# The convolved input's projection as one token chunk, turned by VectorE and DRAM, with the convolution fifteen tiles later

### Which function is being tuned?

```python
(r_q, r_k, r_v, a_cq, a_ckv, a_kpe, l_x, l_v, l_o, l_i, l_f, c_q, z) = _split_cols(x @ w_in, IN_SPLITS)
...
xc = jax.nn.silu(_causal_conv(l_x, ml_conv_w, ml_conv_b))     # y[t] = sum_k w[k] * l_x[t - 3 + k] + bias
xc_h = xc.reshape(b, s, MLSTM_HEADS, HEAD_DIM)
lq = jnp.einsum('bshd,hde->bhse', xc_h, ml_w_q)
lk = jnp.einsum('bshd,hde->bhse', xc_h, ml_w_k)
...
memo = _merge(_mem_attention(c_q, mem, w_mem_kv))
...
y = jnp.concatenate([ret, mla, mls, memo], axis=-1) * jax.nn.silu(z)
return _layernorm(DEEPNORM_ALPHA * x + y @ w_out, ln_g, ln_b)
```

### What does the change do?

`lx` becomes one tok chunk of 512 columns and 16 tiles. VectorE transposes it in squares of 32 x 32 straight from PSUM into the buffer `probT` (step of tile 52), the sync engine stores that to DRAM after pair 30 and loads it back with the squares exchanged into `prob` after pair 33, and ScalarE copies it from there into `LX` (steps of tiles 62 and 63). Before, ScalarE copied one half of each feat accumulator (`part`) and VectorE added the other (`joined`). The convolution's eight steps on VectorE go from tiles 49 to 60 to tiles 64 to 75, SiLU from 65 and 66 to 78 and 79, and `ml_fold` on ScalarE from 77 to 80. Some start-up semaphores are merged.

```diff
-CHUNKS = [("memv", W, "tok"), ("memk", W, "tok"), *_halves("lx", "cq"),
+CHUNKS = [("memv", W, "tok"), ("memk", W, "tok"), ("lx", W, "tok"), *_halves("cq"),
...
-        (44, "part", "lx", 0), (52, "part", "lx", 1),
+        (62, "lx", 0), (63, "lx", 1),
...
-        (65, "silu_conv", 0), (66, "silu_conv", 1), (62, "cq", 0), (70, "cq", 1), (84, "akv", 0), (85, "akv", 1),
-        (77, "ml_fold", 0), (95, "ml_q", 0), (96, "ml_q", 1),
+        (78, "silu_conv", 0), (79, "silu_conv", 1), (62, "cq", 0), (70, "cq", 1), (84, "akv", 0), (85, "akv", 1),
+        (80, "ml_fold", 0), (95, "ml_q", 0), (96, "ml_q", 1),
...
-    _put(DVE_AT, (49, 50, 51, 52, 55, 57, 59, 60)[_j], "conv", _j)
+    _put(DVE_AT, (64, 65, 66, 67, 68, 70, 73, 75)[_j], "conv", _j)
...
-        (36, "turn", "memk"), (211, "turn", "z3"), (228, "turn", "z2"), (45, "joined", "lx", 0), (53, "joined", "lx", 1),
+        (36, "turn", "memk"), (211, "turn", "z3"), (228, "turn", "z2"), (52, "turn", "lx"),
...
-READ_FROM_ACC = ("memk", "z3", "z2")
+READ_FROM_ACC = ("lx", "memk", "z3", "z2")
...
+TURN_OUT_AT = {30: "lx", 47: "mem0", 53: "mem1", 23: "memk", 59: "c", ...
+TURN_IN_AT = {33: "lx", 50: "mem0", 56: "mem1", 26: "memk", 61: "c", ...
...
+        squares["lx"], turn_to["lx"] = (x[:, :, :].rearrange("p a n -> p (a n)") for x in (probT, prob))
...
+                def lx_(i):
+                    wait_turned(act, l, "lx")
+                    act.activation(LX[:, :, PAD + i * P:PAD + (i + 1) * P].rearrange("p j (a r) -> p j a r", a=4),
+                                   turned_tokens("lx", i), ACT.Copy).then_inc(lx_copied.sem, 1)
...
-                    if name == "lx0" and k % 2 == 0:
-                        pe.wait_ge(x_lo.sem, x_lo.at(l, k + 1))
+                    if name == "lx" and k % 2 == 0:
+                        pe.wait_ge(x_lo.sem, x_lo.at(l, k // 2))
...
-                        dve.memset(LX[:, :, 0:PAD], 0.0).then_inc(lx_pad.sem, 1)
-                        dve.wait_ge(lx_pad.sem, lx_pad.at(l, 0))
-                    if s in (0, 4):
-                        wait_joined(dve, l, "lx", s // 4)
+                        link(dve.memset(LX[:, :, 0:PAD], 0.0))
+                        dve.wait_ge(lx_copied.sem, lx_copied.at(l, 1))
```

More of the change, by code:

```diff
@@ L233 @@
     _put(DVE_AT, _s, *_step)
-TURNS = ("c", "cell", "rq", "rk", "ret", "rot", "mla0", "mla1", "memk", "z3", "z2", "mem0", "mem1")
+TURNS = ("lx", "c", "cell", "rq", "rk", "ret", "rot", "mla0", "mla1", "memk", "z3", "z2", "mem0", "mem1")
 TURN_COLS = {n: 6 * P if n == "rot" or n[:3] == "mla" else 4 * SEQ for n in TURNS}
-READ_FROM_ACC = ("memk", "z3", "z2")
-TURN_OUT_AT = {47: "mem0", 53: "mem1", 23: "memk", 59: "c", 74: "rot", 77: "cell", 81: "rq", 89: "mla0", 92: "rk", 95: "mla1",
+READ_FROM_ACC = ("lx", "memk", "z3", "z2")
+TURN_OUT_AT = {30: "lx", 47: "mem0", 53: "mem1", 23: "memk", 59: "c", 74: "rot", 77: "cell", 81: "rq", 89: "mla0", 92: "rk", 95: "mla1",
                110: "z3", 112: "ret", 118: "z2"}
-TURN_IN_AT = {50: "mem0", 56: "mem1", 26: "memk", 61: "c", 76: "rot", 79: "cell", 83: "rq", 92: "mla0", 95: "rk", 98: "mla1",
+TURN_IN_AT = {33: "lx", 50: "mem0", 56: "mem1", 26: "memk", 61: "c", 76: "rot", 79: "cell", 83: "rq", 92: "mla0", 95: "rk", 98: "mla1",
               113: "z3", 115: "ret", 121: "z2"}
@@ L477, in build_trunk @@
         acc_read = [signal(f"acc_read{p}", 0, before=2) for p in range(2)]
-        joined, lo_part = signal("joined", 6), signal("lo_part", 6)
+        joined, lo_part = signal("joined", 4), signal("lo_part", 4)
+        lx_copied = signal("lx_copied", 2)
         kq_split = signal("kq_split", 4)
@@ L492, in build_trunk @@
         angles, tables = signal("angles", 0), signal("tables", 0)
-        filled, ready = signal("filled", 0), signal("ready", 0)
+        ready = signal("ready", 0)
         cols_in = signal("cols_in", 1, step=16)
@@ L503, in build_trunk @@
         conv_done, xc_done = signal("conv_done", 1), signal("xc_done", 2)
-        lx_pad = signal("lx_pad", 1)
         sq_done, var_done, rms_done = signal("sq_done", 2), signal("var_done", 2), signal("rms_done", 2)
@@ L513, in build_trunk @@
         max_done, exp_done, prob_done = signal("max_done", 8), signal("exp_done", 4), signal("prob_done", 8)
-        qr_done, kr_zero = signal("qr_done", 2), signal("kr_zero", 0)
+        qr_done = signal("qr_done", 2)
         cell_var, cell_pow = signal("cell_var", 1), signal("cell_pow", 1)
@@ L605, in A @@
             return acc[:, acc_turn(l, CI[name])[1], i, :]
-        JOINED = [("lx", 0), ("lx", 1), ("cq", 0), ("cq", 1), ("z1_", 0), ("z1_", 1)]
+        JOINED = [("cq", 0), ("cq", 1), ("z1_", 0), ("z1_", 1)]
         def wait_joined(eng, l, name, q):
@@ L612, in sums @@
         def sums(name, q):
-            if name == "lx":
-                return LX[:, 2 * q:2 * q + 2, PAD:PAD + SEQ]
             if name[0] == "z":
@@ L781, in _ @@
         def _(pool):
-            pool.wait_ge(ready.sem, 1)
+            pool.wait_ge(ready.sem, 2)
             def root(dst, src, n):
@@ L811, in _ @@
                 load_mem(act, q)
-            act.wait_ge(ready.sem, 1)
+            act.wait_ge(ready.sem, 2)
             act.activation(warm[:, :], half[:, 0:1], ACT.Copy)
@@ L1040, in _ @@
                 steps = {"m_hi": m_hi, "normalise": normalise, "rotary": rotary, "x_hi": x_hi_, "y_hi": y_hi_, "memk": hi_of("memk"), "wukv": hi_of("wukv"), "ckvT": hi_of("ckvT"), "wuq": hi_of("wuq"), "cqT": hi_of("cqT"),
-                         "cq": hi_of("cq"), "part": part_, "mem_exp": mem_exp, "mem_pT": hi_of("mem_pT"),
+                         "cq": hi_of("cq"), "lx": lx_, "part": part_, "mem_exp": mem_exp, "mem_pT": hi_of("mem_pT"),
                          "mla_exp": mla_exp, "silu_conv": silu_conv, "akv": akv, "aq": aq,
@@ L1081, in _ @@
             pe.sem_inc(tile_used.sem, RING)
-            pe.wait_ge(filled.sem, 1)
+            pe.wait_ge(ready.sem, 1)
             for _ in range(9):
@@ L1233, in mla_scores @@
                         pe.wait_ge(rotary_turned.sem, rotary_turned.at(l, 1))
-                        pe.wait_ge(kr_zero.sem, 1)
+                        pe.wait_ge(ready.sem, 3)
                         stand_alone(pe)
@@ L1396, in _ @@
         def _(dve):
-            dve.memset(tmp[:, 0:P], 1.0).then_inc(filled.sem, 1)
+            dve.memset(tmp[:, 0:P], 1.0).then_inc(ready.sem, 1)
             dve.memset(half[:, :], -0.5).then_inc(ready.sem, 1)
             dve.memset(krT[ROT:P, 0, :], 0.0)
-            dve.memset(krT[0:ROT, 1, :], 0.0).then_inc(kr_zero.sem, 1)
+            dve.memset(krT[0:ROT, 1, :], 0.0).then_inc(ready.sem, 1)
             for p in range(2):
@@ L1973, in stream_columns @@
         return r(OUTCOL[c], w)
-    if name[:2] in ("lx", "cq"):
+    if name[:2] == "cq":
         return r(COL[name[:2]] + int(name[2]) * FEAT, FEAT)
```

### What did one profiled run look like?

How to read it: one execution, slowest core, us unless ns; L and a number is a source line. 1 busy time by engine, 2 the same in 40 slices (tenths; PEclk the granted TensorE clock), 3 DMA queues, 4 the chain that set the end, 5 groups by cost and what they waited for, 6 DMA issues and landing times.

```text
span 891.0 us, 13209 instructions
## 1 busy us (share of the span) xinstructions
PE 884.9 (99%) x4548; PEld 759.8 (85%) x4548; DVE 661.6 (74%) x1312; ACT 490.7 (55%) x914; POOL 18.0 (2%) x18
## 2 busy tenths in 40 slices
PE   9999999999999999999999999999999999999997
PEld 8888998888888888888888889888888888888896
DVE  6869697877685677766668887968778747689865
ACT  6655775545555346544476556746354653575551
POOL 0000000000000000000000000000000001000001
PEclk9999999999999999999999999999999999999999
DMA  9796498447778687665665966875485865976932
GB/s 358 276 340 201 144 268 271 153 139 226 234 232 287 212 244 254 209 190 191 191 192 187 310 227 171 282 248 158 145 268 177 287 197 154 286 228 230 339 98 94
DMA packets 69650, 198.19 MB, mean 222 GB/s; under 512 B 8136, under 2 KB 21712, under 8 KB 68944
## 3 DMA queue, kind: packets, MB, share of 16 engines
q1 hardware_dynamic: 69008, 196.31, 67.8%
q10 hardware_dynamic: 576, 1.05, 0.4%
HBM read 182.38 MB, written 14.95 MB: 221 GB/s over the span
## 4 chain that ended last, share of the span: by engine, by line
PE 98%; issue 1%; DMA 0%; ACT 0%; POOL 0%; DVE 0%; POOLq 0%; ACTq 0%; DVEq 0%
PE acc L1335 24%; PE acc L1336 24%; PE acc L1339 24%; PE acc L1350 10%; PE acc L1356 5%; PE work L1102 1%; PE work L1101 1%; PE work L1100 1%; PE work L1240 1%; PE work L1239 1%; PE work L1095 1%; DMA B<-in_mem_t 0%; PE work L1262 0%; PE work L1251 0%; PE work L1179 0%
## 5 line engine op out<-in xcount | busy, mean ns | idle before, releaser
L1059 ACT ACTIVATE hi<-raw 128x512 fp32r<-128x512 f32 (+2 forms) x607 | 358.1, 605 | 317.1 <-PE acc L1339 255.5
L1422 DVE TENSOR_TENSOR lo<-raw,hi 128x512 fp32r<-128x512 f32 (+2 forms) x607 | 388.7, 657 | 174.5 <-ACT hi L1059 165.4
L1335 PE MATMUL acc<-hi,xx 128*128 128x512 f32 (+2 forms) x768 | 285.9, 375 | 0.0
L1336 PE MATMUL acc<-hi,xx 128*128 128x512 f32 (+2 forms) x768 | 283.6, 372 | 0.0
L1339 PE MATMUL acc<-lo,xx 128*128 128x512 f32 (+2 forms) x768 | 223.0, 372 | 0.0
L1335 PEld LDWEIGHTS acc<-hi,xx 128*128 128x128 f32 x768 | 144.6, 188 | 23.6
L1336 PEld LDWEIGHTS acc<-hi,xx 128*128 128x128 f32 x768 | 144.7, 188 | 23.5
L1339 PEld LDWEIGHTS acc<-lo,xx 128*128 128x128 f32 x768 | 140.4, 188 | 24.6
L1350 PE MATMUL acc<-xx,hi 128*128 128x512 f32 x384 | 96.1, 392 | 0.0
L1350 PEld LDWEIGHTS acc<-xx,hi 128*128 128x128 f32 x384 | 69.3, 189 | 12.6
L1356 PEld LDWEIGHTS acc<-xx,lo 128*128 128x128 f32 x384 | 52.4, 190 | 3.7
(11 more groups left out here) (348 smaller groups left out, 972.7 us busy)
## 6 DMA issues: line engine op xcount, KB each, us to landing
raw<-in_w SPq DMA_DIRECT2D x263, 512.0 KB, 4.3
B<-turn SPq DMA_DIRECT2D x80, 128.0 KB, 4.5
raw<-in_w SPq DMA_DIRECT2D x26, 256.0 KB, 2.7
turn<-B SPq DMA_DIRECT2D x12, 512.0 KB, 5.8
raw<-in_w SPq DMA_DIRECT2D x16, 328.0 KB, 3.3
turn<-Y SPq DMA_DIRECT2D x8, 512.0 KB, 5.6
Y<-in_wuq SPq DMA_DIRECT2D x2, 1152.0 KB, 8.6
Y<-in_x_t SPq DMA_DIRECT2D x4, 512.0 KB, 8.7
```

Source lines behind the costliest of these rows:

```text
L1059: act.activation(place(l, t, hi), raw[:, s, (t % 2) * w:(t % 2 + 1) * w], ACT.Copy)\
L1335: pe.matmul(o, ah[:, q], hi[:, s, 0:w], start=k == 0, stop=False, skip_group_check=name == "memv")
L1336: pe.matmul(o, al[:, q], hi[:, s, 0:w], start=False, stop=False, skip_group_check=name == "memv")
L1422: dve.tensor_tensor(place(l, t, lo), raw[:, s, (t % 2) * w:(t % 2 + 1) * w], place(l, t, hi).bitcast(F32), ALU.subtract).then_inc(lo_done. ...
```

### How fast was the old version?

| | before |
|---|---|
| time, median of 3 | 892.7 us |
| profiled execution's span | 891.0 us |
| TensorE matmul busy | 884.9 us (99%) |
| TensorE weight load busy | 759.8 us (85%) |
| VectorE busy | 661.6 us (74%) |
| ScalarE busy | 490.7 us (55%) |
| granted TensorE clock | 1.000 |
| chain that ended last | PE 98%, issue 1% |
| DMA moved | 198.19 MB, 222 GB/s |

### Did it help?

Slower: a run takes 1.7% more time than it did.

The changed kernel takes 907.8 us (median of four runs, 906.0 to 911.2) against 892.6 us before (also four runs): ratio 1.017, 95% interval 1.0159 to 1.0182, so 15.2 us slower. The profiled execution has a span of 904.2 us (its own time is 906.0 us), 13.2 us more than the span of before.

The account below looks back on a forecast made before the run. TensorE was taken to bound the kernel, with VectorE and ScalarE only having to keep ahead. The terms summed as 892.7 - 1.1 + 2 x (2.5 + 1.0) = 898.6 us, range 891.6 to 903.5.

Parts of the forecast that it names:

- the arrival of the turned input: Before the first memory scores: input must have landed and been copied; DRAM trip starts only three pairs earlier, no size given.
- ScalarE's term: SiLU between two heads' exponentials: 4.4 us of work against 1.36 us waiting and about one tile's lead; 1.0 us lost per layer.
- VectorE's term: Before the first memory scores: six convolution steps, nearly 5.9 us, against 3.36 us free; about 2.5 us lost per layer.
- The other side that the forecast named: Exchange lands early, helpers keep full lead at the narrow tiles, only the saving is left: 891.6 us; no separate chance given.
- TensorE saves 1.1 us by the token form: Projection of the convolved input: 2.72 us per pair instead of 2.79, eight pairs in each of two layers, 1.1 us saved.
- Layer 1 was taken to be like layer 0: Both layers were given the same loss, counted as 2 x (2.5 + 1.0) us.

### Why was the prediction wrong in its size?

The forecast was 898.6 us, with a range of 891.6 to 903.5: slower by some 6 us. It is 907.8 us, slower by 15.2. The direction was right, and so were the table loads that the moved SiLU brings. The step that failed is the arrival of the turned input: the forecast named a late start and put no time on it, and it cost 8.4 us. Of the two terms that it did put a size on as a loss, ScalarE's came out nearly three times as large, and VectorE's, taken by itself, under half.

The main cause of the loss is twofold. First, the turned input reaches ScalarE too late, and takes from VectorE and ScalarE the lead with which they would have entered the narrow tiles (256 columns, from tile 64 on). With its trip through DRAM (the exchange) one pair of tiles earlier, and layer 1's gain rows (2 MB for the norm) no longer in front of it, the changed kernel took 899.4 us, so 8.4 of the 15.2 us were this. Second, the convolution and its SiLU now stand where tiles are narrow and ScalarE is among exponentials. These late places alone, in the kernel before with its old form and no exchange, cost 7.5 us (900.5 against 893.0). The two, less the 1.1 us saved by the token form, come to 14.8 of the 15.2.

Against the forecast, the late arrival adds 8.4 us, ScalarE's term 3.8 (2.9 instead of 1.0 in each of two layers), and VectorE's term takes off 3.2 (1.8 instead of 5.0 in all): 9.0 of the 9.2 us that it was off. The other side that the forecast named, 891.6 us if the exchange lands early, didn't come either: with waits of only 0.41 and 0.55 us for it the kernel took 899.4.

- **TensorE saves 1.1 us by the token form** (tokens on the partitions in the projection of the convolved input). This held. The 16 tiles of a layer take 21.76 us (49.67 to 71.43) where the eight feature pairs took 22.3, and with two of the convolution's four taps left out layer 0's scores came 0.6 us earlier than in the kernel before.
- **VectorE is about 2.5 us short per layer at the first memory scores.** In layer 0 the scores came 2.4 us late, but the near match is luck, for the term as it was meant gave 1.0 and 0.8 us with the late places alone. The forecast took the start of VectorE's work, 91.75, from a kernel in which nothing hurried VectorE there. It could have begun earlier: its first convolution step ran at 90.91 with the late places alone, at 90.10 with the exchange a pair earlier, and at 92.60 in the changed kernel. From that step to the scores VectorE took about the same time in all three, 10.2, 10.2 and 10.0 us. VectorE was busy 9.3 us of it each time. So in this stretch VectorE's work sets the length, and when it can begin sets the rest. Taking away either is enough in layer 0: half of the taps, with the exchange as late as in the change, made the scores 0.6 us early, and the earlier exchange, with all taps, left them only 0.2 late.
- **A late start may add to this, said the forecast.** This is the step that failed, since the forecast named it and put no time on it; it cost 8.4 us. ScalarE takes its steps in a fixed order, so waiting for the exchange holds up the `hi` tiles behind it, VectorE has none to subtract (2.96 us idle just ahead of its fullest stretch), and TensorE runs its lead down. The forecast could have asked for the distance: the loads follow pair 33, ScalarE wants the data at tile 62, four tiles ahead of that pair's own, and loads of this kind take 4.5 us from issue to landing by the page before.
- **Layer 1 was taken to be like layer 0.** It isn't: the sync engine issues 2 MB of gain rows after pair 32, just ahead of the exchange after pair 33. ScalarE waited 5.44 us instead of 2.95, TensorE stopped for 2.40 us, and the stretch up to the scores grew by 4.9 us where layer 0's grew by 2.4. With these rows after pair 40 the kernel took 904.3 us. The Trainium skill, "DMA: Bandwidth & Descriptors", section "Queues, rings and completion order", says that each DMA engine takes the descriptors of one ring in order. The trace fits: issued 2.8 us behind the gain rows, the exchange's loads took 5.8 to 6.2 us to land, against 3.0 to 3.7 without these rows ahead, in layer 0 as in layer 1 once the rows came later.
- **ScalarE costs 1 us per layer.** The mechanism was right, a table load for the SiLU and another for the exponential behind it, but the stretch behind the scores grew by 2.9 us, and by 2.8 and 2.9 with the late places alone. The forecast had set 4.4 us of added work against a wait of 1.36 us and a lead of one tile. With Identity in place of SiLU, which removes both loads, 1.4 and 1.5 us of the 2.9 went. The traces point to the SiLU's four activations, 1.8 us of ScalarE ahead of the tiles that come late, for the other half, but no run moved them back alone; with Identity, half of the taps and later gain rows together, 1.3 and 1.4 us stayed. The wait of 1.36 us, for a maximum that comes from VectorE, was no reserve to fill: with Identity a wait of 0.88 us stands there while TensorE still loses time.

The Trainium skill, "ScalarE: Activation LUTs", section "Table sets: the hidden batching unit", advises to group activations by table set. The traces agree: with Identity, which needs no load between the exponentials, the stretch behind the scores lost 1.4 and 1.5 us instead of 2.9. Its section "What ACT_TABLE_LOAD costs" puts a switch at about 2.66 us, 1.28 for the load and 1.38 for a drain. The load measures 1.28 us here, but it starts 0.02 us behind the instruction before it (105.92 + 0.42, 106.36), and the exponential starts 0.01 us behind the load (106.36 + 1.28, 107.65), so no drain is seen, and the measurement decides.

Left open: between runs the changed kernel varies by 5 us. With the gain rows later it varies by 1.2, which points at the landing behind them. But with Identity and these rows in their old place four runs lay within 0.3 us, so this is not shown, and how the time of one landing comes about stays open.

### What carries over to other kernels?

Where engines keep a fixed order of steps, a step that waits for a DMA takes the lead away from everything behind it, so count the tiles between the issue of a load and its use, and look at what else the queue carries in each layer at that place. A slot counted in tiles isn't a slot in time: fifteen tiles later meant tiles of half the width, with half the time for the same work. Before an activation is moved, look which functions stand to its left and right.

### What did the runs show of the hardware?

In the changed kernel with half of the taps left out, TensorE stopped for 3.56 us in layer 1 and came back at a granted clock of 0.50, the 1.2 GHz level: eight matmuls of 512 columns took 3.75 us where they had taken 2.00 before the stop, and eight of 256 took 1.91 instead of 1.11. After the stop of 2.40 us in the changed kernel the first eight took 2.73. So a helper that was late by 3.6 us cost about 6 there (3.56 + 1.75 + 0.80) where nothing else was slower than TensorE. In the changed kernel itself this second part was hidden: from VectorE's first convolution step to the scores it took 10.0 us in both layers (92.60 to 102.55, 539.04 to 549.04), whatever the clock.
